# A decoder step with two-level Winograd products: quarter sums divided over two pairs, and the sixth down pair's mean, centring and squares one product later

**Profiler page.** One profiled execution on the slowest core, in us unless ns is written; L12 is line 12 of the kernel. 1 busy time (PEld: TensorE's weight loads), 2 busy tenths in 40 slices (PEclk: granted clock), 3 DMA queues, 4 the chain that ended last, 5 costly groups with the idle time before them and its releaser, 6 DMA issues.

```text
span 2503.7 us, 34135 instructions
## 1 busy us (share of the span) xinstructions
PE 2403.4 (96%) x12589; PEld 2004.6 (80%) x12589; DVE 1697.1 (68%) x2854; ACT 704.6 (28%) x1427; POOL 856.6 (34%) x916
## 2 busy tenths in 40 slices
PE   8999999999999999998998889999999999999997
PEld 7788888888887647896776667788878888888886
DVE  5665666588953287898688866424676656667875
ACT  2122222200033166662232245602322222210014
POOL 5344444455553101110000021413434444454561
PEclk9999999999999999999999879999999999999998
DMA  6021213374201313320000021103011312247301
GB/s 178 18 93 51 88 65 102 110 288 147 80 22 34 90 34 94 99 79 18 1 18 1 9 62 37 50 1 101 9 51 60 102 51 85 68 165 287 132 24 68
DMA packets 136931, 192.37 MB, mean 77 GB/s; under 512 B 18472, under 2 KB 85144, under 8 KB 136512
## 3 DMA queue, kind: packets, MB, share of 16 engines
q1 hardware_dynamic: 129328, 169.71, 20.2%
q0 software_dynamic: 7440, 20.49, 3.0%
HBM read 160.12 MB, written 30.06 MB: 76 GB/s over the span
## 4 chain that ended last, share of the span: by engine, by line
PE 85%; DVE 10%; ACT 2%; POOL 2%; issue 1%; DMA 1%; SPq 0%; DVEq 0%; POOLq 0%; ACTq 0%
PE ps L1914 36%; PE ps L2008 15%; PE ps L704 8%; PE ps L709 6%; PE ps L1041 4%; PE ps L771 2%; PE ps L929 2%; PE ps L2011 2%; PE ps L903 2%; PE ps L749 1%; PE ps L830 1%; PE ps L762 1%; PE ps L916 1%; DVE aux L1488 1%; POOL big L2796 1%
## 5 line engine op out<-in xcount | busy, mean ns | idle before, releaser
L1914 PE MATMUL ps<-big 128*128 128x258 f32 x1760 | 409.6, 380 | 0.3 <-DVE big L2343 0.2
L1914 PEld LDWEIGHTS ps<-big 128*128 128x128 f32 x1760 | 333.5, 190 | 50.8 <-issue 1.4
L2179 ACT ACTIVATE down_weights<-ps 128x258 f32<-128x258 f32 x370 | 143.1, 387 | 710.4 <-PE ps L1914 710.3
L2439 DVE TENSOR_TENSOR down_weights<-ps,down_weights 128x258 f32<-128x258 f32 x330 | 139.4, 425 | 267.0 <-ACT down_weights L2179 191.6
L704 PE MATMUL ps<-acts,weight_ring 128*128 128x344 f32 x768 | 236.6, 459 | 0.0
L704 PEld LDWEIGHTS ps<-acts,weight_ring 128*128 128x128 f32 x768 | 142.5, 191 | 78.1 <-issue 12.7
L2743 POOL TENSOR_TENSOR big<-weight_ring 128x256 f32<-128x256 f32 x100 | 75.1, 753 | 349.4 <-PE ps L1914 315.4
L2008 PE MATMUL ps<-big,aux 128*128 128x258 f32 x840 | 190.7, 381 | 4.1 <-DVE big L2551 3.2
L2008 PEld LDWEIGHTS ps<-big,aux 128*128 128x128 f32 x840 | 158.8, 189 | 28.8 <-DVE big L2551 4.0
L709 PE MATMUL ps<-weight_ring,acts 128*128 128x256 f32 (+3 forms) x864 | 179.2, 362 | 0.0
L709 PEld LDWEIGHTS ps<-weight_ring,acts 128*128 128x128 f32 (+1 forms) x864 | 142.2, 180 | 26.6 <-issue 1.3
(11 more groups left out here) (445 smaller groups left out, 4637.9 us busy)
## 6 DMA issues: line engine op xcount, KB each, us to landing
big<-scratch_hidden SPq DMA_DIRECT2D x12, 2838.0 KB, 11.0
weight_ring<-ffn_wd SPq DMA_DIRECT2D x8, 2816.0 KB, 9.8
scratch_hidden<-down_weights SPq DMA_DIRECT2D x40, 516.0 KB, 2.8
weight_ring<-ffn_wg SPq DMA_DIRECT2D x20, 1024.0 KB, 7.9
weight_ring<-ffn_wu SPq DMA_DIRECT2D x20, 1024.0 KB
down_weights<-ffn_wd SPq DMA_DIRECT2D x4, 2816.0 KB, 20.5
weight_ring<-w_in SPq DMA_DIRECT2D x9, 1024.0 KB, 5.9
big<-x_prompt SPq DMA_DIRECT2D x8, 512.0 KB, 5.5
```

The lines of the kernel that those rows point to most:

```text
L1914: last = M(PS[:, 3 * e + bank, 0:TQ], lhs[:, i, :], rhs[:, i, :], start=begin and i == 0, stop=end and i == n - 1, skip_group_check=True)
L2179: A(st(e, c), PS[:, 3 * e, 0:TQ], ACT.Copy).then_inc(cp_done, 1)
L2439: V.tensor_tensor(out, PS[:, 3 * e + bank, 0:TQ], st(e, part), ALU.add).then_inc(add_done, 1)
```

**Starting point.**

| what | value |
|---|---|
| median of 3 runs | 2500.47 us (2498.33 to 2503.56) |
| profiled execution, its span | 2505.44 us, 2503.7 us |
| TensorE matmul busy | 2403.4 us (96%) |
| VectorE, ScalarE, GpSimd busy | 1697.1, 704.6, 856.6 us |
| chain that ended last | PE 85%, DVE 10%, ACT 2%, POOL 2% |
| 93.3 to 105.5 us: PE and DVE busy, granted clock | 10.64 and 11.73 us of 12.20, 1.00 |
| 105.5 to 117 us: PE and DVE busy, granted clock | 8.94 and 10.81 us of 11.50, 0.70 |
| 1832 to 1844 us: PE and DVE busy, granted clock | 7.41 and 11.72 us of 12.00, 1.00 |

**Reference program.**

```python
def layer_norm(x, g, b):
    mu = jnp.mean(x32, -1, keepdims=True)
    xc = x32 - mu
    var = jnp.mean(xc * xc, -1, keepdims=True)
    return xc * lax.rsqrt(var + LN_EPS) * g + b
def swiglu(x, wg, wu, wd):
    return (jax.nn.silu(x @ wg) * (x @ wu)) @ wd
def ffn_sublayer(x, wg, wu, wd, g, b):
    return layer_norm(DN_ALPHA * x + 0.5 * swiglu(x, wg, wu, wd), g, b)
# one layer: ffn_sublayer, then an attention and recurrence mixer with its
# own layer norm, then a second ffn_sublayer; 1032 tokens of 1024 features, D_FF 2816
```

**Modification.** In pair 4 VectorE forms parts 0 and 1 of operand 4, and, at a new place behind the direct additions, parts 0 and 1 of operand 5. Part 2 of both goes to the start of pair 5 and part 3 of both to the middle of pair 5; the second half of operand 3 goes behind the direct additions of pair 5. In down pair 5 the mean matmul goes from behind inner product 6 to behind 7, and the variance with the next group's mean from behind 5 to behind 3. VectorE centres and sums the squares behind the second inner addition instead of ahead of it, scales behind the direct additions, and ScalarE squares behind its third copy.

```diff
-        X_ORDER += [(o, i) for o in (4, 5) for i in (0, 1, 3, 2)] + [(3, i) for i in (0, 1, 3, 2)]
+        X_ORDER += [(o, i) for o in (4, 5) for i in (0, 1)] + [(4, 2), (5, 2), (4, 3), (5, 3)] + [(3, i) for i in (0, 1, 3, 2)]
...
-                        if j == 5 and k == 6:
+                        if j == 5 and k == 7:
                             mean(n0)
-                        elif j == 5 and k == 5:
+                        elif j == 5 and k == 3:
                             var(n0)
                             mean(n0 + 1)
...
-                    if j == 5 and c == 1:
+                    if j == 5 and c == 2:
                         square(n0)
-                    elif j == 5 and c == 2:
                         sd(n0)
                         gain(n0)
                         square(n0 + 1)
...
-                elif p == 3:
+                elif p == 3 and i < 2:
                     quarter_sums(ff, (6, 7)[i], (0, 1, 3))
-                elif p == 4:
-                    quarter_sums(ff, (4, 5)[i], (0, 1, 3, 2))
+                elif p == 4 and i != 1:
+                    quarter_sums(ff, 4 if i == 0 else 5, (0, 1))
+                elif p == 5 and i == 0:
+                    quarter_sums(ff, 4, (3,))
+                    quarter_sums(ff, 5, (3,))
                 elif p == 5:
-                    quarter_sums(ff, 3, ((0, 1), (3, 2))[i])
+                    quarter_sums(ff, 3, ((0, 1), (3, 2))[i - 1])
...
                     outer_add(ff, p, e, "D")
+                first_sums(ff, p, 2)
...
-                elif j == 5:
-                    centre(n0)
-                    sqsum(n0)
                 elif j == 6:
                     scale(n0 + 1)
                 down_inner_add(ff, j, 1)
                 if j == 3:
                     matrix_sum(ff, 3)
                 elif j == 5:
-                    scale(n0)
-                    centre(n0 + 1)
+                    centre(n0)
+                    sqsum(n0)
                 for e in range(2):
                     dve.wait_ge(ffn_mm, up_count(ff, p, 3, e))
                     down_outer_add(ff, j, e, "D")
+                if j == 5:
+                    scale(n0)
+                    centre(n0 + 1)
                 down_inner_add(ff, j, 2)
...
                     elif p == 5:
+                        for o in (4, 5):
+                            quarter_sums(ff, o, (2,))
                         weight_sums(ff, 1, 0, 0)
```

**After the run.** Change in run time: +0.31%.

The kernel after takes 2509.3 us (2508.49 to 2514.99) against 2501.18 us for the kernel before in the same comparison: ratio 1.0031, interval 1.0021 to 1.0041, slower by 8.1 us. It lies above the range given (2493.5 to 2505).

The account below looks back on a forecast made before the run. TensorE was taken to bound the kernel, held by VectorE's instruction order where the change acts. Up pairs about -5 us and down pairs +4 in all gave about -1 us: 2499.5 us, range 2493.5 to 2505.

Parts of the forecast that it names:

- Pairs 4 and 5 of the up part would gain about 5 us: Up pairs 4 and 5, both layers: -8.7 us of old waits, +5 of new, -1.5 from the clock, about -5 us.
- The waits were to fall by 3.7 us: Up pairs: 8.7 us of waits go; per layer about 1.5 us come ahead of inner product 4, 1 ahead of pair 6.
- The stretch at the lower clock in the first layer: Up pairs, first layer: the stretch at granted clock 0.70 should vanish with its gaps, worth about 1.5 us.
- The mean's wait of 2.24 us: Down pair 5: TensorE's wait for the mean, 2.24 us per layer, disappears behind product 7, which lasts about 4.5 us.
- The chain from product 5 to the summed squares: Down pair 5: copy and addition, centring, squares and their sums take about 8 us; product 3 covers 5.2; variance waits 2.8.
- its last term: Down pair 5: the sums of squares closing the chain from product 5, put at 2.4 to 3.5 us.
- Pair 6 would lose another 1.5 us at its variance: Down pair 6: scaling and the next centring delay its rows, so its variance waits another 1.5 us per layer.

**Why the prediction was wrong.**

The main cause: the change moved the layer norm's summing of squares in down pair 5 to where GpSimd runs its long subtractions, and there VectorE and GpSimd take turns by whole instructions. VectorE's last two additions took 2.83 and 2.98 us where they take 0.70 and 0.43 with GpSimd idle, so TensorE waited 7.2 us for the variance in each of the two layers. With GpSimd's subtractions held back until the squares were summed, the wait was 2.5 us and the kernel took 1.0002 of the time before instead of 1.0031. With them cut from 1280 elements into pieces of 256 the wait was 3.1 us and the ratio 1.0005. The intervals of these two (0.9991 to 1.0014 and 0.9993 to 1.0018) end below that of the whole change (1.0021 to 1.0041).

Point by point:

- *Pairs 4 and 5 of the up part would gain about 5 us.* The sum was right by the trace of the kernel after (3.3 us in the first layer, 1.7 in the second), but by luck: its terms were off and made up for each other. The waits were to fall by 3.7 us and fell by 2.3: ahead of inner product 4 of pair 5 stood 2.5 us in each layer and not 1.5, ahead of pair 6 0.5 and not 1, and 0.5 stayed in pair 4. The stretch at the lower clock in the first layer was to give 1.5 us and gave 2.7. Timed alone, with the layer norm as before, this part gave ratio 0.9991 (0.9979 to 1.0003), a gain of 2.5 us that isn't clear of zero. Its profile shows slow matmuls behind the new wait of 2.5 us, which cost 0.8 us, and behind the old wait for the mean, which cost 1.7; what they cost in the other executions isn't shown.
- *The mean's wait of 2.24 us would vanish behind product 7.* Right, in both layers.
- *The chain from product 5 to the summed squares would be 8 us long, and the variance would wait 2.8 us.* The chain was named rightly, and without GpSimd beside it the wait was 2.5 us. The step that failed is its last term: the sum of the squares was put at 2.4 to 3.5 us and took 7.1 (from 702.54 to 709.65). The upper figure came from the trace before, where GpSimd added 258 elements at a time (0.73 us alone) next to it, and the last two additions took 1.12 and 0.84 us:

```profile
695.92 6.06 POOL L2796 TENSOR_TENSOR big<-big,acts 128x258 f32<-128x258 f32 x6
...
699.40 1.12 DVE L2305 TENSOR_TENSOR big<-big 128x516 f32<-128x516 f32 x1
...
700.55 0.84 DVE L2306 TENSOR_TENSOR big<-big 128x258 f32<-128x258 f32 x1
```

The forecast carried the delay there, 0.4 us for each, over to the new place. But the delay goes by the length of one GpSimd instruction, and the instructions at the new place are 1280 elements long (2.49 and 2.91 us in the kernel before, where none of these additions met them).

- *Nothing was put down for the clock behind the new wait.* After 7.2 us without a product the granted clock stood at 0.50, and the matmuls of the variance and the next mean with the ten behind them took 1.6 us longer. So per layer: 7.2 - 2.24 + 1.6 = 6.6 us, against 6.5 read between the same products (28.2 to 34.7).
- *Pair 6 would lose another 1.5 us at its variance, since scaling and the next centring come later.* It lost nothing. The next group's squares were ready at 721.67 us, and VectorE began to sum them only at 728.44, behind an inner addition of pair 6. From the first product of pair 6 to its variance it took 13.9 us before and after.

Sum: 13 us of loss in the two layers less 5 of gain, 8 us, and 8.1 us were measured. That they agree so closely is partly chance: timed alone, the layer norm with the quarter sums as before lost 15.9 us (ratio 1.0062, 1.0045 to 1.0079), and the quarter sums gained 2.5. The product of the two ratios exceeds 1.0031 by about the width of the intervals, which is left open.

The turns can be read from the rows of the changed kernel. GpSimd's instruction at 702.59 took 3.49 us, and 2.45 when held back until VectorE was done: it began beside VectorE's first addition, which ran its usual 1.23 us. VectorE's second addition began at 703.81 and ended at 706.64, just behind the end of that instruction at 706.08. GpSimd's next one took until 709.37, and VectorE's third addition ended at 709.65. The Trainium skill, "SBUF — State Buffer", section "SBUF: two separate sides", says that a VectorE operation with two SBUF inputs and a GpSimd operation that reads SBUF contend for one pair of ports, and that the pair is an exclusive lock, kept for a whole instruction by whoever starts first. The traces here agree: 2.83 us against 0.70, and 1.01 us once GpSimd's instructions were short. Centring, which reads one of its inputs from PSUM, took 2.29 us beside a GpSimd instruction of 1280 elements, and 2.30 with GpSimd idle.

That the place was wrong for this reason and not for the later mean was only half shown. With centring and the squares put back ahead of the second inner addition, and only the matmuls of the mean and the variance one product later, the variance of pair 5 no longer waited and pair 5 gained 2.5 us against the kernel before. But the next group's last addition then met a GpSimd instruction in pair 6 (3.01 us instead of 0.43), pair 6 lost 5.9 us, and the kernel stood at ratio 1.001 (1.0 to 1.0021).

**What to carry to other kernels.**

Before moving a VectorE instruction with two SBUF inputs, look at what GpSimd runs at the new place, and price each such instruction of a dependent chain with the length of one GpSimd instruction, not with a percentage. Where the two must meet, short GpSimd instructions or a wait that keeps GpSimd out of the chain bring most of it back (here 6.5 and 7 us of 8). And a wait removed for one consumer shifts all others: check the next chain of the same kind for a new meeting.

**What the runs showed of the hardware that was not expected.**

A wait of TensorE of 2.5 to 2.7 us was followed by the lower clock in some cases of the same code and not in others. The five profiled kernels with the divided quarter sums all wait 2.5 us ahead of inner product 4 of pair 5, in both layers; slow matmuls followed in 4 of these 10 cases. In the kernel before the stretch behind the wait of 2.72 us stood at 0.70 in the first layer, and behind that of 2.71 us at 1.00 in the second. What decides it, no run here shows. All four waits of 7.2 us (two kernels with the moved layer norm, two layers each) were followed by slow matmuls.

The stretch from the mixer's first product to pair 4 of the second layer, the same in all kernels, took from 1070.9 to 1078.1 us over the profiled kernels, with a mean granted clock of 0.88 to 0.92 between 1370 and 1600 us. This is of the size of what was to be measured, and it is why spans of single executions were not compared here, but stretches between the same products.
